# Expert loop of TensorE written out, expert weights in 2 MB pieces into 7 buffers

## The diff under test

The loop over the first seven experts becomes seven copies of its body on TensorE (the eighth stays as it is; the loops of SyncE, VectorE and ScalarE stay loops). A piece becomes 4096 numbers a partition, 2 MB, in 7 buffers in the same room; an expert has 21 pieces. The order of the matmuls and the total of bytes stay. The first loads are issued at the same four steps, 2, 4, 4 and 4 MB.

```diff
-PIECE = 2048
+PIECE = 4096
 NPC = 3 * D * E_FF // (P * PIECE)
-RAW = 14
+RAW = 7
...
-        RAW_AT = (4, 5, 0, 1, 2, 3, 6, 7, 12, 13, 8, 9, 10, 11)
+        RAW_AT = (2, 0, 1, 3, 6, 4, 5)
...
                 if name == "w2":
-                    rows = bass.ds(e * E_FF + lo + 256 * i, 256)
+                    rows = bass.ds(e * E_FF + lo + 512 * i, 512)
                     src = a["moe_w2"][0].rearrange("e f n -> (e f) n")[rows, :]
-                    src = src.rearrange("(p k) n -> p k n" if width == 1024 else "(k p) n -> p k n", p=P)
-                    dst = dst.rearrange("p (k n) -> p k n", k=2)
+                    if width == 1024:
+                        src = src.rearrange("(j p k) n -> p j (k n)", j=2, p=P)
+                        dst = dst.rearrange("p (j n) -> p j n", j=2)
+                    else:
+                        src = src.rearrange("(k p) n -> p k n", p=P)
+                        dst = dst.rearrange("p (k n) -> p k n", k=4)
...
             sp.wait_ge(g_ready, 4)
-            for p in range(2):
-                load_piece(p, 0)
+            load_piece(0, 0)
             sp.wait_ge(ro_done, 8)
-            for p in range(2, 6):
+            for p in range(1, 3):
                 load_piece(p, 0)
             sp.wait_ge(wo_ready, 6)
-            for p in range(6, 10):
+            for p in range(3, 5):
                 load_piece(p, 0)
             sp.wait_ge(wo_ready, 8)
-            for p in range(10, RAW):
+            for p in range(5, RAW):
                 load_piece(p, 0)
...
-                    for i in range(width // 256):
+                    for i in range(width // 512):
                         w = landed_piece(first_piece[kind, s] + i)
...
-                        for kk in range(2):
-                            j, h = (i, kk) if nh == 2 else (2 * i + kk, 0)
+                        for kk in range(4):
+                            j, h = (2 * i + kk // 2, kk % 2) if nh == 2 else (kk, 0)
...
-            with pe.Fori(0, NE - 1) as it:
+            for it in range(NE - 1):
                 expert(it)
             expert(NE - 1, True)
```

More of the change, by code:

```diff
@@ L396, in hybrid_step @@
         zeros_set, late_cleared = sem("attn_zeroed"), sem("late_slots_cleared")
-        piece_landed = landed + [sem(f"piece_landed{i}") for i in range(RING, RAW)]
+        piece_landed = landed
         used = sem("piece_used")
@@ L493, in hybrid_step @@
                        ("w1", 3), ("w3", 3), ("w2", 2), ("w2", 3))
-        pieces = [(kind, sb, i) for kind, sb in PIECE_ORDER for i in range(SUPER[sb][1] // 256)]
+        pieces = [(kind, sb, i) for kind, sb in PIECE_ORDER for i in range(SUPER[sb][1] // 512)]
         assert len(pieces) == NPC
@@ L498, in pieces_end @@
         def pieces_end(kind, sb):
-            return first_piece[kind, sb] + SUPER[sb][1] // 256
+            return first_piece[kind, sb] + SUPER[sb][1] // 512
         BLOCKS_LANDED = [16 * sum(blocks[m][1] is not None for m in range(i, N0, RING)) if i < RING else 0 for i in range(RAW)]
-        RAW_AT = (4, 5, 0, 1, 2, 3, 6, 7, 12, 13, 8, 9, 10, 11)
+        RAW_AT = (2, 0, 1, 3, 6, 4, 5)
         def piece_at(p):
@@ L1305, in down @@
                                               w[:, D * kk + 256 * jj:D * kk + 256 * jj + 256], first and t % 2 == 0,
-                                              s == NSB - 1 and i == parts[-1] and kk == 1)
+                                              s == NSB - 1 and i == parts[-1] and kk == 3)
                         last.then_inc(used, 1)
@@ L1315, in expert @@
                 pe.wait_ge(y_taken, count_at(it, 1, 1))
-                down(0, range(2))
+                down(0, range(1))
                 gate_up("w1", 2)
@@ L1319, in expert @@
                 gate_up("w3", 2)
-                down(1, range(4))
+                down(1, range(2))
                 gate_up("w1", 3)
@@ L1323, in expert @@
                 gate_up("w3", 3)
-                down(2, range(2))
+                down(2, range(1))
                 turn_hidden(3)
@@ L1335, in expert @@
                     turn_gathered()
-                down(2, range(2, 4))
-                down(3, range(4))
-            with pe.Fori(0, NE - 1) as it:
+                down(2, range(1, 2))
+                down(3, range(2))
+            for it in range(NE - 1):
                 expert(it)
```

## The computation

```python
def swiglu(h, w1, w3, w2):
    return (jax.nn.silu(h @ w1) * (h @ w3)) @ w2

def moe_swiglu(h, router, w1, w3, w2):
    probs = jax.nn.softmax((h @ router).astype(F32), axis=-1)
    top_p, top_i = lax.top_k(probs, TOP_K)                 # 2 of 8 experts for each token
    top_p = top_p / jnp.sum(top_p, axis=-1, keepdims=True)
    combine = jnp.sum(jax.nn.one_hot(top_i, N_EXPERTS, dtype=F32) * top_p[..., None], axis=-2)
    out = jnp.zeros_like(h)
    for e in range(N_EXPERTS):
        out = out + combine[..., e:e + 1].astype(h.dtype) * swiglu(h, w1[e], w3[e], w2[e])
    return out
```

## Where the time went without the edit

| | |
|---|---|
| median of 3 runs | 1622.75 us (1619.89 to 1624.51) |
| the profiled execution, its own time / its span | 1625.64 us / 1623.8 us |
| mean granted TensorE clock | 0.985 |
| TensorE busy with matmuls, share of the span | 1538.8 us, 95% |
| VectorE, ScalarE busy | 25%, 20% |
| DMA over the span | 501.75 MB, mean 309 GB/s |
| instruction queue (q8) | 189 packets, 3.10 MB |
| loads of expert weights | 336, 1024.0 KB each, 7.4 us from issue to landing (median) |

### Its profile

One profiled execution on the slowest core, in us unless ns is written; L12 is line 12 of the kernel. 1 busy time (PEld: TensorE's weight loads), 2 busy tenths in 40 slices (PEclk: granted clock), 3 DMA queues, 4 the chain that ended last, 5 costly groups with the idle time before them and its releaser, 6 DMA issues.

```text
span 1623.8 us, 48798 instructions
## 1 busy us (share of the span) xinstructions
PE 1538.8 (95%) x22735; PEld 1147.2 (71%) x22735; DVE 408.5 (25%) x697; ACT 331.6 (20%) x560; POOL 27.5 (2%) x43
## 2 busy tenths in 40 slices
PE   7999999999999989998998998998998998999997
PEld 4976899898789878766666666666665765666664
DVE  2465444445755943000000000000000000000113
ACT  2445334334755434000000000000000000000010
POOL 0000000000010100000000000000000000000100
PEclk9999999999999999999999999999999999999999
DMA  9497397767485139999999999999998999999980
GB/s 363 157 335 292 107 370 259 270 214 260 158 315 188 55 130 328 389 395 344 365 392 345 363 394 343 380 396 349 338 402 341 373 399 345 365 389 376 387 363 28
DMA packets 157085, 501.75 MB, mean 309 GB/s; under 512 B 8991, under 2 KB 15310, under 8 KB 144590
## 3 DMA queue, kind: packets, MB, share of 16 engines
q1 hardware_dynamic: 146926, 477.96, 77.5%
q0 software_dynamic: 4560, 16.26, 2.8%
q10 hardware_dynamic: 5392, 4.28, 0.8%
HBM read 485.60 MB, written 12.87 MB: 307 GB/s over the span
## 4 chain that ended last, share of the span: by engine, by line
PE 62%; issue 3%; DVE 1%; ACT 1%; DMA 0%; DVEq 0%; ACTq 0%; POOLq 0%
PE banks L746 59%; PE banks L1289 2%; PE banks L1240 0%; DVE ring L2069 0%; ACT hT L1396 0%; DMA out<-arena 0%; PE banks L1139 0%; DMA arena<-in_state_hgrn 0%; DVE arena L2273 0%; PE banks L1103 0%; ACT arena L1750 0%; ACT L1673 0%; DVE arena L2083 0%; ACT arena L1594 0%; ACT ring L1615 0%
## 5 line engine op out<-in xcount | busy, mean ns | idle before, releaser
L746 PE MATMUL banks<-pieces,arena 128*32 128x256 f32 (+1 forms) x17664 | 896.6, 365 | 44.5 <-issue 44.4
L746 PEld LDWEIGHTS banks<-pieces,arena 128*32 128x32 f32 x17664 | 588.8, 112 | 341.0 <-issue 53.4
L1701 ACT ACTIVATE arena<-banks 128x768 f32<-128x768 f32 (+1 forms) x32 | 23.4, 731 | 673.5 <-PE banks L746 673.5
L2219 DVE TENSOR_TENSOR arena<-arena,banks 128x768 f32<-128x768 f32 (+1 forms) x32 | 27.3, 854 | 481.5 <-PE banks L746 481.5
L2227 DVE COPY arena<-banks 128x768 f32<-128x768 f32 (+1 forms) x32 | 27.4, 858 | 407.1 <-PE banks L1289 407.1
L746 PE MATMUL banks<-input_high,dense_high 128*128 128x256 f32 x352 | 100.9, 287 | 0.1
L746 PE MATMUL banks<-input_low,dense_high 128*128 128x256 f32 x352 | 99.5, 283 | 0.0
L746 PE MATMUL banks<-input_high,dense_low 128*128 128x256 f32 x352 | 99.5, 283 | 0.0
L1944 DVE TENSOR_TENSOR dense_low<-ring,dense_high 128x1024 fp32r<-128x1024 f32 x66 | 79.6, 1223 | 17.3 <-ACT dense_high L1498 17.2
L746 PEld LDWEIGHTS banks<-input_high,dense_high 128*128 128x128 f32 x352 | 67.4, 191 | 8.9 <-issue 8.9
L1498 ACT CAST dense_high<-ring 128x1024 fp32r<-128x1024 f32 x66 | 68.6, 1047 | 8.4 <-PE banks L746 8.1
(11 more groups left out here) (267 smaller groups left out, 1347.1 us busy)
## 6 DMA issues: line engine op xcount, KB each, us to landing
pieces<-in_moe_w SPq DMA_DIRECT2D x336, 1024.0 KB, 7.4
ring<-in_w_ada SPq DMA_DIRECT2D x24, 2048.0 KB, 12.4
ring<-in_ffn_w SPq DMA_DIRECT2D x15, 2048.0 KB, 11.6
ring<-in_hg_w_f SPq DMA_DIRECT2D x4, 2048.0 KB, 18.4
expert_rows<-arena POOLq DMA_DIRECT2D x13, 512.0 KB, 10.4
ring<-in_mla_w_o SPq DMA_DIRECT2D x2, 2048.0 KB, 18.5
ring<-in_hg_w_i SPq DMA_DIRECT2D x2, 2048.0 KB, 7.6
ring<-in_hg_w_q SPq DMA_DIRECT2D x2, 2048.0 KB, 7.7
```

The costliest lines, as they stand in the source:

```text
L746: return pe.matmul(o_, lhsT=l, rhs=r, start=start, stop=stop, skip_group_check=True)
L1701: act.activation(e_silu[:, 0:width], gate_place[:, 0:width], ACT.Silu).then_inc(esilu, 1)
L2219: dve.tensor_tensor(e_hid[:, 0:width], e_silu[:, 0:width], up_place[:, 0:width], ALU.mult).then_inc(ehid, 1)
```

## A guess before measuring

The prediction took TensorE, not the weights, to bound the experts' stage. It summed 22 us from six loop turns and 6 us from faster matmuls to 28 us saved, giving 1595 us, range 1578 to 1610.

## Timing with the edit

The edit saved 1.3% of the run time.

The changed kernel takes 1600.67 us (median of 4 runs, 1598.85 to 1606.37) against 1622.33 us before: a ratio of 0.9873 with a 95% interval of 0.9844 to 0.9902. That is 21.7 us less; forecast were 1595 us and 28 us less. The profiled execution is the longest of the four (1606.37 us), so I compare stages and gaps, not spans: from the first to the last matmul on the weights it took 949.5 us where the kernel before took 971.5.

What follows compares the result with a forecast made beforehand.

Steps and rivals of the forecast that it cites:

- TensorE is the limit of the experts' stage, the weights follow: Experts' stage: TensorE waits for no named transfer; the faster pace needs some 385 GB/s of weights, 413 were reached in expert eight.
- A turn written out costs 3.0 us of gaps in place of 6.7, which wins 22 us: TensorE's gaps at expert heads: 3.7 us won at each of the loop's six jumps back, 22 us.
- The slow matmuls behind the long gap give back 6 us: 91 matmuls after each jump's gap, 45 ns each against 28: 1.5 us a turn, up to 9 us, 6 counted.
- The 2 MB pieces count as nothing, since bytes and room stay and several pieces lie ready: Weight loads: larger pieces alone change nothing, 0 us; buffers come free in coarser steps.
- The small gaps are instructions that arrive too slowly for the short matmuls: First block of each expert: small TensorE gaps are late instructions, which the change does not remove.
- The way to slower: Turns between experts: fetches and 2 MB weight pieces share DMA engines, TensorE starves; ends near 1632 us, slower has chance 0.05.

## Review

### Why the prediction was right in direction and too high in size

The main cause: TensorE's loop over seven experts made it pause 4.90 to 5.05 us at each of six jumps back, because its instructions had to be brought anew by DMA, beside the traffic of the weights. The instruction queue carried 189 packets of 256 instructions with the loop and 180 without, and with a quarter of the weights' bytes the pause fell to 2.2 to 3.0 us. Written out alone, with the weights still in 1 MB pieces, the seven experts made the kernel 26 us faster (1597.41 against 1623.48 us before, ratio 0.9827, 0.9798 to 0.9855). The larger pieces did not help: put alone into the kernel with its loop they made it 11 us slower (1634.69 us, ratio 1.0068, 1.0040 to 1.0097). Both together give the measured 1600.67 us, 21.7 us less than before; forecast were 28 us. Below, the stage is the time from the first to the last matmul on the weights, the gaps are TensorE's idle time in it, and a head is the beginning of an expert.

**TensorE is the limit of the experts' stage, the weights follow.** Right. After the change TensorE still had no wait for a transfer, the DMA queue waited 843 us for TensorE, and 384 GB/s were moved in the stretch at a turn where 295 were before.

**A turn written out costs 3.0 us of gaps in place of 6.7, which wins 22 us.** Right for the straight code: with it alone the gaps of the stage fell from 44.4 to 23.3 us, by 21.1, and a head costs 3.1 us. In the changed kernel they fell only to 30.3, by 14.1, 4.3 us a head.

**The slow matmuls behind the long gap give back 6 us.** Right in size for the straight code alone: its stage became 26.6 us shorter, 5.5 more than its gaps did. Of an upper limit of 9 us two thirds had been counted, without a reason for that share, so the nearness is in part luck. In the stretch at the first turn the mean granted clock was 0.89 before, a part of it at 1.2 GHz, and 1.00 (2.4 GHz) after. Behind other gaps the clock still fell after the change, to a mean of 0.91 at the head of the eighth expert. With both changes the stage lost 22.0 us, 7.9 more than the gaps.

**The 2 MB pieces count as nothing, since bytes and room stay and several pieces lie ready.** This step failed. It asked only whether the weights come in time, which they did. What suffers is the coming of instructions: the gaps stand at the same matmuls as with 1 MB pieces and are longer. With the loop they grew from 44.4 to 49.6 us, and the stage by 11.3 us in all, the other 6 us being slower matmuls; in straight code they grew from 23.3 to 30.3 us, and the stage by 4.6 us, since matmuls lost less to the clock. In straight code the times alone (1597.41 and 1600.67 us, ratios 0.9827 and 0.9873) have intervals that overlap, so the loss there rests on the stage (944.9 against 949.5 us) and the gaps of one profiled execution each. Filling each 2 MB buffer by two transfers of 1 MB did not help (1635.82 us with the loop, 1603.11 us straight), so the size of a transfer is not the reason; the steps of 2 MB in which buffers come free are the likeliest that is left. Why the larger pieces cost stays open: the fewer waits and the other buffer places that came with them were not tested apart.

**The small gaps are instructions that arrive too slowly for the short matmuls.** Right, and now shown from two sides. In straight code the gaps follow one another at 127 or 128 matmuls, 256 instructions with their weight loads, and not at the ends of pieces. With straight code and an eighth of the weights' bytes moved from the second expert on, all of them vanished, TensorE was busy in 799.86 of 800 us, and the kernel took 1566.77 us. With the loop kept and a quarter of the bytes, the gap at the jump did not vanish. A packet of instructions took about 1 us with the full traffic and with an eighth of it (0.9% of the time of 16 DMA engines over 800 us for 117 packets, 1.0% for 124), so what the traffic stretches is more likely the wait before a packet than the packet itself.

The Trainium skill, "Runtime: NRT & Kernel Launch", section "Instruction fetch mechanics", says that an engine gets its instructions in blocks of 256 by DMA, and that a taken branch to a place outside the window at hand waits for a fetch. The traces agree: gaps 256 instructions apart, 4.9 us at a jump. The same section calls the crossing from block to block mostly hidden; here it was not, up to 3.3 us at a crossing among the short matmuls, and the measurement decides. The Trainium skill, "DMA: Bandwidth & Descriptors", section "Queues, rings and completion order", says that a DMA engine takes turns between its queues at packet granularity; the gaps that go with the weights' traffic fit that, while no run here shows the turns themselves.

**The way to slower, TensorE starving on instructions or weights with 2 MB pieces, for 5 us more an expert than the straight code wins.** It was there for the instructions, but smaller: seven experts took 835.9 us in place of 829.3 with straight code, about 1 us an expert, and 869.2 in place of 856.5 with the loop, under 2 us.

### What to carry to other kernels

A gap with no releaser at the head of a loop body, and smaller ones a constant count of instructions apart, were here an engine waiting for its own code; look for that spacing before blaming the data, and compare the packets of the instruction queue. Where such a loop runs beside heavy DMA traffic, write it out, here some 4.3 us a turn (26 us over six), and change the transfers in a run of its own: coarser buffers in the same room cost time here (11 us with the loop) though TensorE never waited for their data.

### What was not expected of the hardware

Instructions and weights compete in earnest: with weights at 380 GB/s, 256 instructions came every 5.9 us or so, too slow for 128 matmuls that run in 3.70 us; at 80 GB/s the same code never paused. In the changed kernel the stage still takes 40 us more with the full traffic, 949.5 us against 909.5; 30.3 us of it are gaps.
